# Depthwise convolution of a decoder trunk: 31 taps over VectorE and ScalarE, without GpSimd

**Profiler page.** How to read it: one execution, slowest core, us unless ns; L and a number is a source line. 1 busy time by engine, 2 the same in 40 slices (tenths; PEclk the granted TensorE clock), 3 DMA queues, 4 the chain that set the end, 5 groups by cost and what they waited for, 6 DMA issues and landing times.

```text
span 2638.1 us, 35588 instructions
## 1 busy us (share of the span) xinstructions
PE 2329.4 (88%) x9437; PEld 1630.2 (62%) x9437; DVE 1693.9 (64%) x1753; ACT 1063.3 (40%) x1199; POOL 773.3 (29%) x682
## 2 busy tenths in 40 slices
PE   8652997999999999959999999798999999998995
PEld 4220455666666666638988888454666666666663
DVE  5997455666667676653267887536666666666665
ACT  2334014555555555422234333212545555544552
POOL 3663023434434444310000000002334343443432
PEclk9875998999999999979999999899999999999998
DMA  6110138999999999933322222232999999999994
GB/s 203 44 52 0 40 120 269 346 345 344 334 342 354 347 357 341 311 115 111 90 80 71 82 78 67 82 112 90 352 329 349 332 343 319 349 350 304 352 333 147
DMA packets 189297, 592.57 MB, mean 225 GB/s; under 512 B 18781, under 2 KB 88453, under 8 KB 153908
## 3 DMA queue, kind: packets, MB, share of 16 engines
q1 hardware_dynamic: 165140, 517.92, 54.9%
q0 software_dynamic: 24096, 73.88, 11.9%
HBM read 547.11 MB, written 51.38 MB: 227 GB/s over the span
## 4 chain that ended last, share of the span: by engine, by line
DMA 34%; PE 32%; DVE 12%; POOLq 10%; issue 9%; POOL 2%; ACT 1%; SPq 0%; DVEq 0%; ACTq 0%
DMA acc<-BIG,IDXS 30%; PE PS L1455 10%; POOLq L546 8%; DVE BIG L1084 6%; PE PS L1439 5%; PE PS L1237 4%; DMA BIG<-xrows,IDXG 3%; PE PS L1271 2%; PE PS L1367 2%; PE PS L1346 2%; POOL IDXG L572 1%; PE PS L1468 1%; PE PS L1493 1%; POOL IDXS L586 1%; PE PS L1333 1%
## 5 line engine op out<-in xcount | busy, mean ns | idle before, releaser
L995 DVE TENSOR_TENSOR WL<-W,WH 128x2048 fp32r<-128x2048 f32 x276 | 620.4, 2289 | 190.4 <-ACT WH L691 190.4
L1367 PE MATMUL PS<-W,BIG 128*128 128x512 f32 x1104 | 513.1, 609 | 2.0 <-DVE BIG L1007 2.0
L691 ACT ACTIVATE WH<-W 128x2048 fp32r<-128x2048 f32 x276 | 512.3, 1907 | 5.2 <-DMA W<-in_exp_w_up 2.8
L1346 PE MATMUL PS<-WH,XH 128*128 128x512 f32 x1104 | 444.8, 403 | 0.7 <-DVE XL L988 0.7
L595 POOL DMA_INDIRECT acc<-BIG,IDXS x138 | 335.3, 2429 | 355.8 <-issue 319.6
L1346 PE MATMUL PS<-WH,XL 128*128 128x512 f32 x1104 | 433.0, 392 | 0.0
L1346 PE MATMUL PS<-WL,XH 128*128 128x512 f32 x1104 | 431.3, 391 | 0.0
L1367 PEld LDWEIGHTS PS<-W,BIG 128*128 128x128 f32 x1104 | 206.2, 197 | 210.5 <-issue 207.9
L988 DVE TENSOR_TENSOR XL<-PS,XH 128x1024 fp32r<-128x1024 f32 x138 | 169.0, 1225 | 142.0 <-ACT XH L685 142.0
L1333 PE MATMUL PS<-ident,BIG 128*128 128x128 f32 x1104 | 156.7, 286 | 95.8 <-DMA BIG<-xrows,IDXG 93.8
L1346 PEld LDWEIGHTS PS<-WH,XL 128*128 128x128 f32 x1104 | 208.1, 188 | 45.0
(11 more groups left out here) (233 smaller groups left out, 3106.1 us busy)
## 6 DMA issues: line engine op xcount, KB each, us to landing
W<-in_exp_w_gate SPq DMA_DIRECT2D x138, 1024.0 KB, 6.6
W<-in_exp_w_up SPq DMA_DIRECT2D x138, 1024.0 KB, 8.8
W<-in_exp_w_down SPq DMA_DIRECT2D x138, 1024.0 KB, 7.8
RAW<-in_w_kv SPq DMA_DIRECT2D x48, 512.0 KB, 3.8
RAW<-in_attn_w_q SPq DMA_DIRECT2D x24, 512.0 KB, 3.7
W<-in_conv_w_in SPq DMA_DIRECT2D x8, 1024.0 KB, 11.4
acc<-BIG SPq DMA_DIRECT2D x9, 512.0 KB, 3.7
W<-in_conv_w_out SPq DMA_DIRECT2D x4, 1024.0 KB, 6.5
```

Source lines behind the costliest of these rows:

```text
L691: A(WH[:, s, c, :], W[:, 3 * s + c, :], ACT.Copy).then_inc(s_wh[l], 1)
L995: v.tensor_tensor(WL[s][:, c, :], W[:, 3 * s + c, :], WH[:, s, c, :].bitcast(F32), ALU.subtract).then_inc(s_wl[l], 1)
L1346: last = mm(PS[:, 3 + s, :].rearrange("p (a b) -> p a b", a=2), a, w, start=(k == 0 and i == 0), stop=(k == KT - 1 and i == 2))
L1367: last = mm(PS[:, 5 + h, :], HTm[:, s, k * P:(k + 1) * P], wd[:, k, h * 512:(h + 1) * 512], start=(k == 0), stop=(k == 1))
```

**Old kernel.**

| | before |
|---|---|
| time, median of 3 runs | 2628.21 us (2623.14 to 2629.42) |
| profiled execution, its own time | 2639.86 us |
| its span in the profile | 2638.1 us |
| TensorE matmuls busy | 2329.4 us (88%) |
| VectorE busy | 1693.9 us (64%) |
| ScalarE busy | 1063.3 us (40%) |
| GpSimd busy | 773.3 us (29%) |

**Computes.**

```python
CONV_WIDTH = 31

def conv_module(x, w_in, b_in, w_dw, b_dw, ln_g, ln_b, w_out, b_out):
    h = x @ w_in + b_in
    a, g = jnp.split(h, 2, axis=-1)
    h = a * jax.nn.sigmoid(g)
    h = lax.conv_general_dilated(
        h, w_dw[:, None, :].astype(h.dtype), window_strides=(1,),
        padding=[(CONV_WIDTH - 1, 0)], dimension_numbers=("NWC", "WIO", "NWC"),
        feature_group_count=D_MODEL) + b_dw
    h = jax.nn.silu(layernorm(h, ln_g, ln_b))
    return h @ w_out + b_out
```

**Patch.** ScalarE makes only tap 0 with the bias, into `Y`. VectorE makes taps 1 to 30: tap 1 as a plain product into `Y2`, then the even taps onto `Y` and the odd ones onto `Y2`, and at the end of the tile adds `Y2` to `Y`. GpSimd's additions, the ring `TP` and the delayed join are gone.

```diff
-        TP = big(18944, 4, T)
-        Y2 = big(20992, 4, T)
+        Y2 = big(18944, 2, T)
...
-            for j in range(KT):
-                for w in range(1, POOL_TAPS):
-                    i = j * POOL_TAPS + w
-                    pool.wait_ge(s_tp, i + 1)
-                    pool.tensor_tensor(Y[:, j, :], Y[:, j, :], TP[:, i % 4, :], ALU.add).then_inc(s_yp, 1)
-                    pool.wait_ge(s_yp, j * (POOL_TAPS - 1) + w)
...
                 act.wait_ge(s_h, j + 1)
-                for w in range(POOL_TAPS):
...
-                    A(TP[:, i % 4, :], tap, ACT.Copy, scale=weight).then_inc(s_tp, 1)
+                A(Y[:, j, :], HP[:, j, 0:T], ACT.Identity, scale=dwT[:, j, 0:1], bias=vecT[:, 16 + j:17 + j]).then_inc(s_yp, 1)
...
-            def join(j):
-
-                dve.wait_ge(s_yp, (j + 1) * (POOL_TAPS - 1))
-                v.tensor_tensor(Y[:, j, :], Y[:, j, :], Y2[:, 2 * (j % 2), :], ALU.add).then_inc(s_y, 1)
-
             for j in range(KT):
                 glu(j)
                 dve.wait_ge(s_h, j + 1)
                 if j >= 2:
                     dve.wait_ge(s_y, j - 1)
 
-                for w in range(POOL_TAPS, TAPS):
-                    to = Y2[:, 2 * (j % 2) + (w - POOL_TAPS) % 2, :]
+                for w in range(1, TAPS):
+                    to = Y2[:, j % 2, :] if w % 2 else Y[:, j, :]
                     tap, weight = HP[:, j, w:w + T], dwT[:, j, w:w + 1]
-                    if w >= POOL_TAPS + 2:
+                    if w == 2:
+                        dve.wait_ge(s_yp, j + 1)
+                    if w >= 3:
                         dve.wait_ge(s_dve, chain[0] - 1)
                     chain[0] += 1
-                    if w < POOL_TAPS + 2:
+                    if w == 1:
                         v.tensor_scalar(to, tap, weight, None, ALU.mult).then_inc(s_dve, 1)
                     else:
                         v.scalar_tensor_tensor(to, tap, weight, to, ALU.mult, ALU.add).then_inc(s_dve, 1)
-                    if w == POOL_TAPS + 5 and j >= 1:
-                        join(j - 1)
                 dve.wait_ge(s_dve, chain[0])
-                link(v.tensor_tensor(Y2[:, 2 * (j % 2), :], Y2[:, 2 * (j % 2), :], Y2[:, 2 * (j % 2) + 1, :], ALU.add))
-            join(KT - 1)
+                v.tensor_tensor(Y[:, j, :], Y[:, j, :], Y2[:, j % 2, :], ALU.add).then_inc(s_y, 1)
```

More of the change, by code:

```diff
@@ L21 @@
 TAPS = 31
-POOL_TAPS = 11
 HEADS = 8
@@ L203, in build @@
         s_ag, s_sg, s_h, s_y = sem("glu_products"), sem("glu_sigmoid"), sem("glu_out"), sem("conv_out")
-        s_yp, s_tp = sem("conv_first_taps"), sem("tap_products")
+        s_yp = sem("conv_first_tap")
         s_mu, s_yc, s_sq, s_vm = sem("mean_ready"), sem("centred"), sem("squared"), sem("variance_steps")
```

**Predicted.** VectorE was taken to set the convolution's pace: 1.67 + 29 x 0.667 + 0.70 + 0.08 gives 21.8 us per tile, 174.4 for eight against 201.1, so 2628.2 - 26.6 = 2601.6 us, range 2594 to 2612.

**After the run.** Run time went down by 1.2%.

| | before | after |
|---|---|---|
| time, median of 4 runs | 2625.68 us (2621.37 to 2629.42) | 2596.43 us (2584.15 to 2604.33) |
| profiled execution, its own time | 2639.86 us | 2604.33 us |
| its span in the profile | 2638.1 us | 2602.6 us |
| VectorE busy | 1693.9 us | 1663.1 us |
| ScalarE busy | 1063.3 us | 1010.0 us |

The ratio after to before is 0.9876, with a 95% interval of 0.9839 to 0.9913. VectorE makes 88 more fused taps than before and is busy 30.8 us less.

A forecast was written before the change was run, and what follows sets the result against it.

The forecast's parts named there:

- the shared taps cost VectorE nearly as much as doing them: Depthwise convolution: the ten taps that GpSimd and ScalarE carry cost VectorE nearly what making them itself would.
- a tap alone costs 0.667 us: VectorE's fused taps: 0.667 us each with GpSimd idle, 1.17 as GpSimd starts adding; 29 taps make 19.34 us.
- The way to a slower kernel: Long run of dependent taps at 0.92 us each: tile 29.1 us, stage 233, time about 2660; chance of slower 0.03.
- one VectorE operation passes for each addition: Convolution: slow taps read as one VectorE operation let through per GpSimd addition, 1.68 us each.
- four slow taps: VectorE's four fused taps as GpSimd starts adding, in the kernel before: 4.68 us, 1.17 each.
- The tile, mis-sized: VectorE's work on one channel tile of the convolution: 21.8 us forecast, 174.4 for eight tiles.
- the closing addition: End of each tile, adding the two sums on VectorE: 0.70 us, with gaps of about 0.08 counted besides.
- The start of the tile: From the start of the gated product to the first fused tap: stays at 1.67 us.
- 26.6: Forecast saving of the convolution stage in us: 201.1 before less 174.4 for eight tiles.
- the saving reaches the end: Behind the convolution nothing has its own clock, so the whole 26.6 us should come off the end, giving 2601.6 us.

**Why the prediction was right about the cause, and where its range fell short.**

- **The main cause.** The kernel got faster because GpSimd's additions had been holding VectorE up, on the critical path of the convolution's stage (from the first gated product to the last mean matmul). With these 80 additions alone left out of the kernel before, the stage fell from 201.07 to 119.81 us, 1.02 us for each; with 80 unrelated additions put into the kernel after, it rose from 172.72 to 250.52 us, 0.97 us for each, and with 40 to 210.15 us, 0.94 for each. The prediction held that the shared taps cost VectorE nearly as much as doing them. They cost it more: sharing took 81.3 us, and doing them takes 172.72 - 119.81 = 52.9 us.
- **That a tap alone costs 0.667 us.** The prediction read this from three taps at the end of a tile, where GpSimd was idle. In the kernel after, 29 in a row take 19.31 us, 0.666 each. The way to a slower kernel that it named, a long run of dependent taps at 0.92 us each, did not occur.
- **That one VectorE operation passes for each addition.** The prediction inferred this from four slow taps and the length of GpSimd's additions. With ten spare additions for each tile VectorE had ten operations in 15 us beside them, and 21 in 13 us once they had ended, so it holds. ScalarE's products, which ran in the same stretches, are not the cause: with ten of them put back for each tile the stage took 172.75 us, against 172.72 without.
- **The tile, mis-sized.** The prediction summed 21.8 us for a tile; it took 21.57. The term most off is the end of the tile: the closing addition with 0.70 us and 0.08 us of gaps, one after the other, 0.78 us. But in the kernel after nothing makes the next gated product wait for that addition to end, and it starts 187.07 - (167.13 + 19.31) = 0.63 us after the last tap. The start of the tile and the taps came out 0.04 and 0.03 us shorter than summed. So the stage saved 28.35 us and not 26.6.
- **That the saving reaches the end: the step that failed.** The first gather of the experts starts 28.4 us earlier, so the stage's saving passes through the rest of the first layer's convolution and its routing. Behind that the prediction took the kernel as fixed and put its movement at nothing, so the lower bound of its range was 2594 us. The median of 2596.43 us lies above that, but the ratio of 0.9876 times 2625.68 gives 2593.1, just below: a saving of 32.6 us, 4.2 more than the stage's. What lies behind the stage isn't fixed. In six traced kernels with the same expert layers (before, after, and after with spare products, writes, or five or ten additions) the first expert layer takes 714 to 737 us from the first to the last copy of gather indices and the second 733 to 754, in no order of the stage's length, and what lies between them 697 to 701. In the profiled pair the first took 731.5 us against 727.5 before and the second 743.0 against 752.5; with 1.6 us less elsewhere that makes the 7 us behind the stage. The interval of the saving, 22.8 to 42.3 us, holds both 26.6 and 28.35, so it isn't shown that the change gained anything behind the stage; that the result fell just past the lower bound may be chance. What makes the expert layers differ from run to run was not tried.

**What to carry to other kernels.**

Before work is moved to GpSimd to relieve VectorE, compare how long VectorE's own instructions take where GpSimd runs and where it doesn't: here a tap of 0.667 us that takes 1.6 us beside an addition was the sign. Work given to GpSimd pays only if doing it on VectorE would take longer than the delay that it brings. Here the delay was about 1 us for an addition of 128x512, and a tap on VectorE, which makes the product as well, takes 0.667 us. Where an engine's help stands on the critical engine's way, a kernel with that help left out, even if its output lacks it, prices the delay directly.

**What the runs showed of the hardware.**

- Additions on GpSimd and two-input taps on VectorE go by turns. With ten spare additions for each tile in the changed kernel, the ten take 16.06 us beside VectorE's operations, one operation to each, and a tap then takes 1.6 to 1.7 us where it takes 0.667 alone. This holds though the two work on different buffers and wait for nothing of each other. The Trainium skill, page "SBUF — State Buffer", section "Who interferes with whom", calls the pair of ports that the two share an exclusive lock; the turns in the trace agree with it.
- The plain product of a tap, with one input, was held up as well: 0.49 us alone, 1.60 us beside GpSimd's additions and 1.25 us with ten GpSimd writes of 128x1024 in their place, which did not hold up the two-input taps (29 in 19.28 us). That of these taps the one with a single input was the only one delayed by writes had not been expected. The same page of the Trainium skill, in the same section, names such single-input products among the operations that can run in a mode which takes the shared pair; the rows agree, 1.25 us against 0.49.
- ScalarE's products beside the taps cost VectorE nothing: 29 taps took 19.30 us with ten of them put back for each tile, and 19.31 us without.
